# Second attention: joint transposes of the meta-key probabilities of two query units

**Profiler page.** One profiled execution on the slowest core, in us unless ns is written; L12 is line 12 of the kernel. 1 busy time (PEld: TensorE's weight loads), 2 busy tenths in 40 slices (PEclk: granted clock), 3 DMA queues, 4 the chain that ended last, 5 costly groups with the idle time before them and its releaser, 6 DMA issues.

```text
span 2038.5 us, 37421 instructions
## 1 busy us (share of the span) xinstructions
PE 2019.0 (99%) x13376; PEld 1806.0 (89%) x13376; DVE 1321.1 (65%) x2199; ACT 853.3 (42%) x1499; POOL 1161.9 (57%) x1395
## 2 busy tenths in 40 slices
PE   9999999999999999999999999999999999999998
PEld 8889899999999988898998998777788888888987
DVE  7677757857746868857857768865512457857654
ACT  5444534432423477724432425344422234433433
POOL 6544356676657522146675767744445556666755
PEclk9999999999999999999999999999999999999999
DMA  5222122132233311122132223322222223232322
GB/s 189 73 73 82 53 83 93 63 127 90 88 110 104 104 32 43 32 89 93 63 131 97 93 94 106 112 81 77 81 93 99 88 83 95 82 123 83 124 83 83
DMA packets 51986, 183.06 MB, mean 90 GB/s; under 512 B 5648, under 2 KB 7824, under 8 KB 51856
## 3 DMA queue, kind: packets, MB, share of 16 engines
q1 hardware_dynamic: 50304, 178.87, 26.6%
q10 hardware_dynamic: 1552, 2.42, 0.3%
HBM read 179.17 MB, written 2.10 MB: 89 GB/s over the span
## 4 chain that ended last, share of the span: by engine, by line
PE 93%; DVE 4%; issue 1%; ACT 1%; POOL 0%; DMA 0%; DVEq 0%; SPq 0%; ACTq 0%
PE ps L797 25%; PE ps L798 24%; PE ps L799 24%; PE ps L921 3%; PE ps L922 3%; PE ps L923 3%; PE ps L1170 2%; PE ps L1187 1%; PE ps L1080 1%; PE ps L1180 1%; PE ps L1111 1%; PE ps L1095 1%; PE ps L869 1%; DVE w_lo L1544 0%; DVE h L1570 0%
## 5 line engine op out<-in xcount | busy, mean ns | idle before, releaser
L731 POOL TENSOR_TENSOR w_lo<-w_raw,w_hi 128x256 fp32r<-128x256 f32 x1140 | 960.4, 876 | 760.9 <-ACT w_hi L2246 744.3
L797 PE MATMUL ps<-x_hi,w_hi 128*128 128x264 f32 (+2 forms) x2504 | 823.1, 329 | 0.1
L798 PE MATMUL ps<-x_lo,w_hi 128*128 128x264 f32 (+2 forms) x2504 | 813.6, 325 | 0.0
L799 PE MATMUL ps<-x_hi,w_lo 128*128 128x264 f32 (+2 forms) x2504 | 812.3, 324 | 0.0
L797 PEld LDWEIGHTS ps<-x_hi,w_hi 128*128 128x128 f32 x2504 | 471.3, 188 | 49.9 <-issue 5.4
L798 PEld LDWEIGHTS ps<-x_lo,w_hi 128*128 128x128 f32 x2504 | 470.8, 188 | 42.1 <-issue 0.2
L799 PEld LDWEIGHTS ps<-x_hi,w_lo 128*128 128x128 f32 x2504 | 471.3, 188 | 39.5
L2246 ACT ACTIVATE w_hi<-w_raw 128x1024 fp32r<-128x1024 f32 x267 | 278.1, 1049 | 68.3 <-PE ps L799 52.5
L797 PE MATMUL ps<-g_hi,w_hi 128*128 128x264 f32 (+3 forms) x648 | 207.9, 321 | 1.0 <-DVE g_lo L1905 1.0
L798 PE MATMUL ps<-g_lo,w_hi 128*128 128x264 f32 (+3 forms) x648 | 205.9, 318 | 0.0
L799 PE MATMUL ps<-g_hi,w_lo 128*128 128x264 f32 (+3 forms) x648 | 205.6, 317 | 0.0
(11 more groups left out here) (278 smaller groups left out, 3055.1 us busy)
## 6 DMA issues: line engine op xcount, KB each, us to landing
w_raw<-stream SPq DMA_DIRECT2D x334, 512.0 KB, 3.5
h<-x_t SPq DMA_DIRECT2D x4, 528.0 KB, 7.2
out_t<-h SPq DMA_DIRECT2D x6, 256.0 KB, 2.3
scratch<-rotary_tables ACTq DMA_DIRECT2D x4, 264.0 KB, 5.4
out_t<-h ACTq DMA_DIRECT2D x2, 256.0 KB, 2.5
par<-params ACTq DMA_DIRECT2D x1, 342.0 KB, 4.8
scratch<-positions ACTq DMA_DIRECT2D x1, 256.0 KB, 2.5
cst<-shape_constants ACTq DMA_DIRECT2D x1, 193.0 KB, 6.2
```

What stands on the lines that cost most here:

```text
L731: last = nc.gpsimd.tensor_tensor(w_lo[:, ring(j), cols], w_raw[:, j % 4, cols], w_hi[:, ring(j), cols].bitcast(F32), ALU.subtract)
L797: nc.tensor.matmul(out_ap, w_hi[:, s, c], xh[:, k, cols], start=first, stop=False)
L798: nc.tensor.matmul(out_ap, w_hi[:, s, c], xl[:, k, cols], start=False, stop=False)
L799: return nc.tensor.matmul(out_ap, w_lo[:, s, c], xh[:, k, cols], start=False, stop=last)
```

**Old kernel.**

| | before |
|---|---|
| median of 3 runs | 2039.36 us (2038.46 to 2040.06) |
| the profiled execution | 2040.34 us, span 2038.5 us |
| PE busy, whole span | 2019.0 us (99%) |
| VectorE (DVE) / ScalarE (ACT) busy, whole span | 1321.1 / 853.3 us |
| chain that ended last | PE 93%, DVE 4%, issue 1%, ACT 1% |
| from 720 to 872 us: PE, weight load, DVE, ACT busy | 150.34, 128.44, 114.16, 109.43 of 152.00 us |
| granted TensorE clock, 720 to 872 us | 1.00 |

**Computes.**

```python
def mla_attention(q_nope, q_rope, k_nope, k_rope, v, q_chunk_blocks, k_chunk):
    L = k_nope.shape[1]
    nb = q_chunk_blocks.shape[0]
    scale = (MLA_NOPE + MLA_ROPE) ** -0.5

    def block(args):
        qn, qr, qc = args
        mask = k_chunk[None, :] <= qc[:, None]
        s = (jnp.einsum('bqhd,bkhd->bhqk', qn, k_nope)
             + jnp.einsum('bqhr,bkr->bhqk', qr, k_rope)).astype(jnp.float32) * scale
        p = jax.nn.softmax(jnp.where(mask, s, -jnp.inf), axis=-1)
        return jnp.einsum('bhqk,bkhd->bqhd', p.astype(v.dtype), v)
    ...
```

**Change tried.** For units 0 and 1, the 16 meta probabilities of unit 0 and those of unit 1 lie next to each other, apart from a gap of 16 zero columns, and one transpose of 64 columns turns both; for units 3 and 4 one transpose does the same. Unit 2 keeps its own. Unit 0's keys are stored with the meta keys last, which makes its scores three matmuls instead of two. A second copy of the meta values, v_meta_low, has them in rows 32 to 47 with zeros elsewhere, for the unit whose meta probabilities land there; it is cleared by a memset and filled by two more copies of ScalarE. The transposed probabilities lie in PSUM in a new order, ScalarE's copies of them have 512, 512, 512 and 128 columns (640, 512, 512 and 256 before), and the exponentials wait for the transposes of their whole group of units.

```diff
--- before.py
+++ after.py
@@ -204,6 +204,7 @@
 
 UNIT_COLS = (528, 400, 272, 144, 128)
 HEAD_KEYS = 512 - UNIT_COLS[1]
+STRIPE = 32
 
 PIECES = [("k", 0), ("r", 0), ("q", 0), ("q", 1), ("k", 1)]
 for _h in range(1, HEADS_B - 3):
@@ -305,17 +306,22 @@
         q_b = carve(4 * T1).rearrange("p (a t) -> p a t", a=4)
         v_rest = carve(3 * D).rearrange("p (b n) -> p b n", b=3)
         v_meta_b = carve(D)
+        v_meta_low = carve(D)
+        at_latent = at[0]
+        pt_four, pt_mid, pt_rest = carve(512), carve(512), carve(640)
+        pt_b = [pt_four, pt_mid[:, 0:384], pt_rest[:, 0:256], pt_rest[:, 384:512]]
+        pt_meta_b = [pt_mid[:, 384:512], pt_rest[:, 256:384], pt_rest[:, 512:640]]
         o_b = carve(2 * T1).rearrange("p (a t) -> p a t", a=2)
-        at_latent = at[0]
-        pt_four, pt_mid, pt_rest = carve(640), carve(512), carve(768)
-        pt_b = [pt_four, pt_mid, pt_rest[:, 0:384], pt_rest[:, 512:768], pt_rest[:, 384:512]]
         rot_b = carve(T1)
         at[0] = at_latent
         latent = carve(5 * T1).rearrange("p (k t) -> p k t", k=5)
         at[0] = at_tables_end
-        prob_b = [carve(P)]
         at_prob = at[0]
-        prob_b = [carve(n) for n in UNIT_COLS[:4]] + prob_b
+        prob_zero, prob_gap, prob_one, prob_two = [carve(n) for n in (UNIT_COLS[0], STRIPE - META, UNIT_COLS[1], UNIT_COLS[2])]
+        at_small = at[0]
+        prob_four, prob_three = carve(STRIPE), carve(UNIT_COLS[3])
+        prob_b = [prob_zero, prob_one, prob_two, prob_three, prob_four]
+        meta_probs = [scratch[:, n:n + 2 * STRIPE] for n in (at_prob + UNIT_COLS[0] - META, at_small)]
         at[0] = at_prob
         r_lat = carve(T1)
         w_krope = swapped[:, 0:KD * ROPE].rearrange("p (b n) -> p b n", b=KD)
@@ -584,10 +590,14 @@
             t, nq, _ = unit(idx)
             return flat[0:nq, at_:at_ + META + P * t]
 
+        def first_key(idx):
+
+            return META if idx else 0
+
         def transposed_b(idx):
 
-            at_ = (5 * 512, 7 * 512, 5 * 512, 6 * 512, 5 * 512 + 384)[idx]
-            return flat[:, at_:at_ + P * (5 - idx)]
+            at_ = (5 * 512, 7 * 512, 5 * 512, 5 * 512 + 384)[idx]
+            return flat[:, at_:at_ + P * (4 - idx)]
 
         def output_b(h, idx):
 
@@ -1163,29 +1173,44 @@
                 wait(pe, exp_done_b, 5 * (h - 1) + group_end(idx))
                 if idx == 0:
                     wait(pe, o_taken_b, 5 * (h - 2) + 2)
-                s = scores_b(idx)
-                for k0, k1 in ((HEAD_KEYS, META + P * t), (0, HEAD_KEYS)) if idx == 0 else ((0, META + P * t),):
-                    if idx == 0 and k0 == 0:
+                s, keys = scores_b(idx), META + P * t
+                if idx == 0:
+                    spans = (META + HEAD_KEYS, keys, HEAD_KEYS), (0, META, P * t), (META, META + HEAD_KEYS, 0)
+                else:
+                    spans = (0, keys, 0),
+                for k0, k1, c in spans:
+                    if idx == 0 and c == 0:
                         wait(pe, o_taken_b, 5 * (h - 1))
-                    last = nc.tensor.matmul(s[:, k0:k1], q_b[rows, h % 4, q0:q0 + nq], k_b[rows, h % 4, k0:k1],
+                    last = nc.tensor.matmul(s[:, c:c + k1 - k0], q_b[rows, h % 4, q0:q0 + nq], k_b[rows, h % 4, k0:k1],
                                             start=True, stop=True)
                 last.then_inc(s_done_b, 1)
 
             def transposes_b(h, idx):
 
-                t, pb, dst = 4 - idx, prob_b[idx], transposed_b(idx)
+                t, pb, k0 = 4 - idx, prob_b[idx], first_key(idx)
                 pe.wait_ge(p_ready_b, 5 * h + idx + 1)
                 wait(pe, pt_ready_b, 5 * h + (1 if idx > 1 else 0))
                 for b in range(t):
-                    nc.tensor.transpose(dst[:, b * P:b * P + P], pb[:, META + b * P:META + b * P + P], ident)
-                nc.tensor.transpose(dst[:, t * P:t * P + P], pb[:, 0:P], ident).then_inc(t_done_b, 1)
+                    last = nc.tensor.transpose(transposed_b(idx)[:, b * P:b * P + P],
+                                               pb[:, k0 + b * P:k0 + b * P + P], ident)
+                if idx == 2:
+                    last = nc.tensor.transpose(ps[:, 5, 256:384], pb[:, 0:P], ident)
+                elif idx in (1, 4):
+                    dst = ps[0:2 * STRIPE, 7, 384:512] if idx == 1 else ps[0:2 * STRIPE, 6, 0:P]
+                    last = nc.tensor.transpose(dst, meta_probs[idx // 4], ident)
+                last.then_inc(t_done_b, 1)
 
             def value_block_b(h, idx, b):
 
                 t, nq, _ = unit(idx)
-                v = v_block(4 if b == t else b)
-                return nc.tensor.matmul(output_b(h, idx), v[:, 64 * h:64 * h + 64], pt_b[idx][:, b * P:b * P + nq],
-                                        start=b == 0, stop=b == t)
+                cols = slice(64 * h, 64 * h + 64)
+                if b == t:
+                    rows = slice(0, P if idx == 2 else 2 * STRIPE)
+                    v = v_meta_low if idx in (1, 3) else v_meta_b
+                    return nc.tensor.matmul(output_b(h, idx), v[rows, cols], pt_meta_b[(0, 0, 1, 2, 2)[idx]][rows, 0:nq],
+                                            start=b == 0, stop=True)
+                return nc.tensor.matmul(output_b(h, idx), v_block(b)[:, cols], pt_b[idx][:, b * P:b * P + nq],
+                                        start=b == 0, stop=False)
 
             def values_of_b(h, *units):
 
@@ -1823,7 +1848,8 @@
                 s, c = scores_b(idx), column_b(h, idx)
                 dve.wait_ge(s_done_b, 5 * h + group_end(idx))
                 if t:
-                    V.memset(s[0:64, META + P * t - 64:], NEG).then_inc(corner_set_b, 1)
+                    end = first_key(idx) + P * t
+                    V.memset(s[0:64, end - 64:end], NEG).then_inc(corner_set_b, 1)
                     dve.wait_ge(corner_set_b, 4 * h + idx + 1)
                 V.tensor_reduce(neg_max_b[0:nq, c:c + 1], s, AX.X, ALU.max, negate=True).then_inc(max_done_b, 1)
 
@@ -2055,7 +2081,9 @@
                     V.memset(buf[ROPE:NOPE, slot, :], 0.0)
             V.memset(v_meta_b, 0.0)
             V.memset(sums_b, 1.0)
-            V.memset(prob_b[4], 0.0).then_inc(zeros_set, 1)
+            V.memset(v_meta_low, 0.0)
+            V.memset(prob_gap, 0.0)
+            V.memset(prob_four, 0.0).then_inc(zeros_set, 1)
             take_latent(5, KKV + 2)
             wait(dve, ss_ready, N_KQ)
             dve.wait_ge(sq_ready, SQ[N_KQ] + 2)
@@ -2496,8 +2524,11 @@
                 act.wait_ge(*((v_group_done, n + 1) if n < 9 else (half_done, J_P + 1)))
                 if n == 8:
                     act.wait_ge(zeros_set, 1)
-                A.activation(v_block(b)[0:nt, 512 * c:512 * c + 512], ps[0:nt, 4 + n % 2, :],
-                             ACT.Copy).then_inc(v_group_taken, 1)
+                last = A.activation(v_block(b)[0:nt, 512 * c:512 * c + 512], ps[0:nt, 4 + n % 2, :], ACT.Copy)
+                if b == 4:
+                    last = A.activation(v_meta_low[STRIPE:STRIPE + META, 512 * c:512 * c + 512],
+                                        ps[0:META, 4 + n % 2, :], ACT.Copy)
+                last.then_inc(v_group_taken, 1)
 
             def take_piece(piece):
 
@@ -2522,7 +2553,7 @@
                 _, nq, _ = unit(idx)
                 s, c = scores_b(idx), column_b(h, idx)
                 act.wait_ge(max_done_b, 5 * h + group_end(idx))
-                wait(act, t_done_b, 5 * (h - 1) + idx + 1)
+                wait(act, t_done_b, 5 * (h - 1) + group_end(idx))
                 A.activation(prob_b[idx][0:nq, 0:s.shape[1]], s, ACT.Exp, bias=neg_max_b[0:nq, c:c + 1],
                              accum_out=sums_b[0:nq, c:c + 1]).then_inc(exp_done_b, 1)
 
@@ -2530,14 +2561,17 @@
 
                 act.wait_ge(t_done_b, 5 * h + idx + 1)
                 wait(act, pv_done_b, 5 * (h - 1) + group_end(idx))
-                A.activation(pt_b[idx], transposed_b(idx), ACT.Copy).then_inc(pt_ready_b, 1)
+                if idx:
+                    A.activation(pt_mid, ps[:, 7, :], ACT.Copy).then_inc(pt_ready_b, 1)
+                else:
+                    A.activation(pt_four, ps[:, 5, :], ACT.Copy).then_inc(pt_ready_b, 1)
 
             def take_rest_b(h):
 
                 act.wait_ge(t_done_b, 5 * h + 5)
                 wait(act, pv_done_b, 5 * h)
                 A.activation(pt_rest[:, 0:512], ps[:, 5, :], ACT.Copy)
-                A.activation(pt_rest[:, 512:768], ps[:, 6, 0:256], ACT.Copy).then_inc(pt_ready_b, 3)
+                A.activation(pt_rest[:, 512:640], ps[:, 6, 0:P], ACT.Copy).then_inc(pt_ready_b, 3)
 
             def head_b(h):
 
```

**After the run.** The kernel now needs 0.73% more time.

The changed kernel takes 2054.11 us (median of 4 runs, 2054.04 to 2055.78), the kernel before 2038.97 us in the same comparison: 15.1 us slower, a ratio of 1.0073 with a 95% interval of 1.0060 to 1.0086. The forecast was 2038.6 us, no change, so it missed.

The account below looks back on a forecast made before the run. The prediction took TensorE to set the pace where the change acts. Its terms, -1.8 us in the heads, +0.9 for clearing and +0.1 for copies, summed to -0.8 us, so 2038.6 us, range 2035.6 to 2040.8.

Parts of the forecast that it names:

- the value products keep their number and columns: Value products in the heads: number and columns unchanged, so the forecast gave them no term in its sum.
- the strongest way to the slower side: Heads paced by the VectorE and ScalarE loop, small matmul 0.22 us, copies ahead exposed: 2041.5 us; slower had chance 0.05.
- TensorE sets the pace: In the heads, the chain through two heads is nearly all TensorE work; one transpose advances it by 0.11 us.
- Two transposes fewer at 0.11 us: Transposes per head fall from 15 to 13, taking 3.5 us of TensorE work from 16 heads.
- The 16-column score matmul: Added score matmul of two instructions per head: taken at 0.08 us, or 1.3 us over 16 heads.
- What waits would eat: Ahead of unit 0 scores (4.6 us, 14 cases) and value products, a shorter TensorE only waits longer; part of 2.2 us lost.
- The other wait that the forecast named: The start of the value products waits 3.8 us in 16 cases; there a shorter TensorE only waits longer.
- ScalarE's shorter copies: Shorter copies of transposed probabilities in the heads release the exponentials a little earlier, and VectorE waits on those; no separate size.
- The gain of 1.8 us in the heads: Net gain counted over the heads, from 2.2 us of TensorE savings not all on the path.
- The cost ahead of the heads: Ahead of the heads, 0.9 us for the second clearing and small gap, plus 0.1 us for two extra ScalarE copies.

**Why the prediction was wrong.**

**The main cause.** The kernel became 15.1 us slower because the change lets four of the five meta products in each head contract over 64 rows while the products around them contract over 128. Each step between the two row counts holds TensorE's next weight load by 0.17 us and breaks the pairing of the products on its two sides; five such steps stretch the value products of a head from 2.00 to 2.94 us, and over the 16 heads, four of which have one step fewer, from 28.8 to 43.2 us. With the products put back to 128 rows and all else of the change kept, the kernel took 2040.99 us against 2039.37 for the kernel before; with 64-row products alone put into the kernel before, it took 2053.13 us against 2039.37.

**The step that failed: "the value products keep their number and columns".** This is true, and the forecast took it to mean that they keep their time. They lost their common shape. The diff shows it in one line, which slices both operands to 64 rows, and the strongest way to the slower side, put at 2041.5 us, did not contain it. It is the step that costs, not the 64-row product: with one more 64-row product a head but two steps fewer the kernel took 2046.88 us, 7.2 us less than the changed kernel. The Trainium skill, "TensorEngine Tiling (Array Packing)", Key Properties, says "Changing tiling mode (not just tile) drains the TensorE". The trace agrees: 0.17 us idle before the load at every step between 128*64 and 64*64, and none between value products of one shape.

**TensorE sets the pace: right, and it is why the miss is so large.** What the value products gained in length, 14.5 us, came through nearly whole: the 16 heads went from 145.25 to 159.89 us, and they were 14.1 us shorter with the products put back to 128 rows. Put alone into the kernel before, the 64-row products lengthened the heads by 13.6 us.

**Two transposes fewer at 0.11 us: right.** Ahead of the scores eight transposes took 1.02 us where nine had taken 1.14 us, and the group behind the scores is one shorter as well.

**The 16-column score matmul: mis-sized.** It was put at 0.08 us, between a price by columns (0.03) and one by instructions (0.22). It costs 0.17 to 0.20 us: issued twice, it lengthened the 16 heads by 3.17 us, and cut out of the larger matmul in the kernel before it lengthened them by 2.66 us and took the time from 2039.46 to 2042.35 us. Its two instructions cost about 0.10 us each, nearly the 0.11 us of a 128-column transpose, for an eighth of the columns: each brings a weight load of 128 columns, and in the trace these loads follow each other at 0.11 us. So the new score matmul gives back nearly all of the 0.22 us a head that the two transposes save.

**What waits would eat: read wrongly.** The forecast took the weight loader's idle time ahead of the scores (4.6 us in 14 cases) for time in which TensorE stood still and in which a shorter TensorE would only wait longer. In the kernel before with the score matmul cut in two this idle time vanished, and the kernel still got slower by 2.9 us: little was hidden in it. The other wait that the forecast named, 3.8 us in 16 cases ahead of the value products, is in nine of the heads no wait for another engine either. It is a gap of 0.17 us where the load shape steps from the transposes' 128*128 to the products' 128*64, as long as the gap that the change then put five times into a head; in the other seven heads it is longer, 0.30 us and more. Whether ScalarE's shorter copies gave anything back, as forecast, no run shows.

**The gain of 1.8 us in the heads: wrong even without the 64-row products.** With these undone the heads took 145.75 us, 0.5 more than before. The savings and costs on TensorE leave about 0.02 us a head of gain (0.22 less 0.20). What took it away is seen in the waits: the value products wait for ScalarE's exponentials 1.5 us in 7 heads in that run, as in the changed kernel, and 0.3 us in one head in the kernel before.

```profile
PE ps L1212 <- ACT scratch L2557: 1.5, 7, 0.2
```

Two things point that way. Ahead of the maximum of units 0 and 1 stand one transpose less (0.11 us) and one small matmul more (0.20 us), and one transpose less stands between the scores and the value products, to cover the exponentials. The first alone does not do it: with the small matmul cut out of the larger one in the kernel before, the value products did not wait for the exponentials at all. How the 0.5 us divides was not tested.

**The cost ahead of the heads: right for the clearing, too high in sum.** 0.9 us was forecast for the second clearing and 0.1 us for the extra ScalarE copies; the stretch from the first clearing to the first scores grew from 22.37 to 23.05 us, 0.7 us. The clearing itself put 1.0 us on the chain. Of this 0.3 us came back before ScalarE's next step, where an addition of VectorE held the chain for 0.62 us instead of 0.96; why is not shown. From there to the first scores it is 19.69 us in both kernels, so the extra copies cost nothing.

Added up, the two profiled executions differ by 14.6 us in the heads and 0.7 us ahead of them, 15.3 us, against 15.1 between the medians. That these agree so well is partly luck: outside these two stretches, where the change does nothing, the same two executions differ by 1.5 us the other way.

**What to carry to other kernels.**

When a diff slices the operands of a matmul to fewer partitions, look at the shapes of the weight loads around it and count the steps: here 0.17 us of idle time each, in a stream that advances by 0.07 us an instruction. A gap before a weight load that nothing releases, where the shape changes, can show this price before any change is made: here it stood ahead of the value products, 0.17 us in nine heads and more in seven. If the other rows are zeros anyway, keep the full 128 rows. Putting products of the smaller shape side by side helps in part: with two steps fewer a head the kernel was 7.2 us faster. And price a small matmul by its instructions and their weight loads, not by its columns; here one small float32 matmul cost nearly what two transposes saved.

**What the runs showed of the hardware that was not expected.**

- The step between 128 and 64 contraction rows costs a gap of 0.17 us, but score matmuls over 96 rows beside transposes over 128 show none: in the kernel with 128-row meta products the score loads, 96*128 and 128*128, wait 0.6 us in total over all heads.
- A step in columns costs the same gap in one place and none in another. From the transposes' loads (128*128) to the value products' (128*64) the gap is there in all 16 heads of the kernel before, 0.17 us in nine of them. A 64-column transpose between 128-column ones shows none (2040.83 against 2040.99 us), and the gap ahead of the value products stays with it. So the shape of the load alone does not tell where a gap comes; what does was not tested.
- A 16-column float32 matmul of two instructions costs 0.17 to 0.20 us. The Trainium skill, "TensorEngine Tiling (Array Packing)", Instruction Overhead, says that a matmul with one column takes as long as one with 60. No run here tests this by itself: the instructions that the doubling added start 0.11 us apart, and so do their weight loads of 128 columns.
- Two value products that write different halves of the PSUM partitions, in one shape, start 0.01 us apart; with a step between them they do not pair.
- An idle weight loader is not an idle TensorE: 4.6 us of its waits disappeared in a run that became 2.9 us slower.
